# GpSimd makes the last quarter of the low half of weight units 3 to 14, and VectorE the first three quarters

## What was changed

For units 3 to 14 (twelve; unit 22, used whole, is outside the range), VectorE subtracts columns 0 to 1535 and GpSimd columns 1536 to 2047, each as soon as the high half is there. TensorE waits for both before the products that need the low half. GpSimd's three-column copies keep their place after the unit behind which VectorE empties that head's bank, so they now alternate with its subtractions. TensorE also waits for the identity matrix before it turns the gate rows.

```diff
+POOL_LOWS = [w for w in range(TOGETHER, INDEX["ux", HEADS - 1] + 1) if w not in WHOLE]
+POOL_FROM = 3 * BANK
...
-            for m in range(HEADS):
+            def keep_inputs(m):
                 pool.wait_ge(ext_ready, m + 1)
                 pool.tensor_copy(lasts[:, m, SAMPLES:SAMPLES + OLD], ext[:, COLS:EXT]).then_inc(last_inputs, 1)
+
+            for w in POOL_LOWS:
+                high, low = split_of(w)
+                part = slice(POOL_FROM, UNIT)
+                pool.wait_ge(*high_done(w))
+                pool.tensor_tensor(low[:, part], raw_of(w)[:, part], high[:, part].bitcast(F32), ALU.subtract).then_inc(pool_lo_ready, 1)
+                for m in range(HEADS):
+                    if w == EVAC_AFTER[m]:
+                        keep_inputs(m)
+            for m in range(HEADS):
+                if EVAC_AFTER[m] > POOL_LOWS[-1]:
+                    keep_inputs(m)
...
+            def wait_low(w):
+
+                pe.wait_ge(*low_done(w))
+                if w in POOL_LOWS:
+                    pe.wait_ge(pool_lo_ready, POOL_LOWS.index(w) + 1)
...
-                pe.wait_ge(*low_done(w))
+                wait_low(w)
...
             def turn_gate():
 
+                pe.wait_ge(ident_in, 16)
                 pe.wait_ge(gate_rows_ready, 2)
...
             def split_low(w):
                 high, low = split_of(w)
+                part = slice(0, POOL_FROM if w in POOL_LOWS else UNIT)
                 dve.wait_ge(*high_done(w))
-                dve.tensor_tensor(low, raw_of(w), high.bitcast(F32), ALU.subtract).then_inc(lo_ready, 1)
+                dve.tensor_tensor(low[:, part], raw_of(w)[:, part], high[:, part].bitcast(F32), ALU.subtract).then_inc(lo_ready, 1)
```

More of the change, by code:

```diff
@@ L262, in build @@
             sem("x_hi_ready"), sem("x_lo_ready"), sem("x_squared"), sem("squares_folded"))
+        pool_lo_ready = sem("pool_lo_ready")
         pairs_added, half_summed, eps_set = sem("pairs_added"), sem("half_summed"), sem("eps_set")
```

## The computation

```python
h = rmsnorm(x, norm_mix_g)
proj = einsum('btd,de->bte', h, w_in)         # u_x, u_gate, u_pool, 1024 columns each
xc, new_conv = causal_conv(u_x, ...)          # width 4
hs, h_last = rg_lru(xc, ...)                  # two gates per head, then a scan over the tokens
y_mix = concat([hs * gelu(u_gate), pool_mix(u_pool, ...)])
x = x + einsum('bte,ed->btd', y_mix, w_out)
f = relu(einsum('btd,df->btf', rmsnorm(x, norm_mlp_g), w_up))      # 2048 x 8192
x = x + einsum('btf,fd->btd', f * f, w_down)                       # 8192 x 2048
```

## The kernel as it stood

| what | us |
|---|---|
| median of three runs | 641.12 |
| the profiled execution's own time | 633.52 |
| its span (core 1, the slowest of the cores) | 631.7 |
| VectorE busy in 80 to 100, 100 to 120, 120 to 140 | 19.17, 19.21, 19.06 of 20 |
| TensorE busy in the same stretches | 16.74, 19.63, 20.00 of 20 |
| DMA share in the same stretches, then in 260 to 600 | 0.47, 0.50, 0.32, then 1.00 |
| one `split_low` of 128x2048 (L879), median in 40 to 190 | 2.284 |
| TensorE and its weight loads waiting in L516 for `raw_lo`, 40 to 190 | 4.5 and 5.5 |

### One profiled run, no edit

How to read it: one execution, slowest core, us unless ns; L and a number is a source line. 1 busy time by engine, 2 the same in 40 slices (tenths; PEclk the granted TensorE clock), 3 DMA queues, 4 the chain that set the end, 5 groups by cost and what they waited for, 6 DMA issues and landing times.

```text
span 631.7 us, 6431 instructions; the slowest of 8 cores (622.0 to 631.7 us)
## 1 busy us (share of the span) xinstructions
PE 587.7 (93%) x2504; PEld 358.9 (57%) x2504; DVE 508.8 (81%) x440; ACT 420.8 (67%) x338; POOL 64.6 (10%) x57
## 2 busy tenths in 40 slices
PE   3999979999899989999999999999999999998991
PEld 3887657776675545566556545545544545544450
DVE  4798999998887988979878778768777777777774
ACT  2954687668887768787676676676666666656562
POOL 1460000000110000040040041033000000000003
PEclk9999999999799999999999999999999999999996
DMA  8997743538699999999999999999999999999951
GB/s 255 336 320 251 250 134 95 172 133 277 224 282 307 332 346 344 344 346 316 335 348 340 340 343 321 342 339 339 343 342 339 334 340 347 340 335 338 341 183 36
DMA packets 28974, 185.24 MB, mean 293 GB/s; under 512 B 3183, under 2 KB 3471, under 8 KB 9224
## 3 DMA queue, kind: packets, MB, share of 16 engines
q1 hardware_dynamic: 27968, 182.04, 85.8%
q0 software_dynamic: 544, 1.60, 1.0%
q10 hardware_dynamic: 432, 1.20, 0.8%
HBM read 184.04 MB, written 0.78 MB: 293 GB/s over the span
## 4 chain that ended last, share of the span: by engine, by line
PE 41%; DMA 36%; DVE 13%; ACT 6%; issue 2%; ACTq 0%; POOL 0%; DVEq 0%
DMA raw<-w_down 25%; PE ps L489 10%; PE ps L484 9%; PE ps L486 9%; DMA raw<-w_up 8%; PE ps L546 5%; DVE raw_lo L879 4%; PE ps L510 3%; ACT w_hi L686 3%; DMA raw<-x_cols 2%; DVE x_lo L1113 2%; PE ps L516 2%; DMA windows<-windows 1%; DVE xc L998 1%; PE ps L558 1%
## 5 line engine op out<-in xcount | busy, mean ns | idle before, releaser
L879 DVE TENSOR_TENSOR raw_lo<-raw,w_hi 128x2048 fp32r<-128x2048 f32 x164 | 377.7, 2316 | 91.2 <-ACT w_hi L686 90.7
L686 ACT ACTIVATE w_hi<-raw 128x2048 fp32r<-128x2048 f32 x164 | 313.4, 1919 | 145.6 <-DMA raw<-w_down 73.3
L489 PE MATMUL ps<-raw_lo,f_hi 128*68 128x512 f32 x252 | 71.2, 404 | 7.6 <-DVE raw_lo L879 6.4
L489 PE MATMUL ps<-raw_lo,x_hi 128*68 128x512 f32 x256 | 70.3, 396 | 2.0 <-DVE raw_lo L879 1.8
L484 PE MATMUL ps<-w_hi,x_hi 128*68 128x512 f32 x256 | 69.9, 395 | 1.7 <-ACT w_hi L686 1.6
L484 PE MATMUL ps<-w_hi,f_hi 128*68 128x512 f32 x252 | 69.2, 396 | 1.9 <-ACT w_hi L686 1.7
L486 PE MATMUL ps<-w_hi,x_lo 128*68 128x512 f32 x256 | 69.5, 393 | 0.0
L486 PE MATMUL ps<-w_hi,f_lo 128*68 128x512 f32 x252 | 68.3, 393 | 0.0
L489 PEld LDWEIGHTS ps<-raw_lo,f_hi 128*68 128x68 f32 x252 | 30.6, 138 | 45.0 <-DVE raw_lo L879 32.3
L467 POOL TENSOR_TENSOR f_rows<-f_rows 68x512 f32<-68x512 f32 x16 | 33.2, 2102 | 195.9 <-ACT f_rows L750 195.9
L489 PEld LDWEIGHTS ps<-raw_lo,x_hi 128*68 128x68 f32 x256 | 33.9, 138 | 30.5 <-DVE raw_lo L879 10.3
(11 more groups left out here) (182 smaller groups left out, 590.1 us busy)
## 6 DMA issues: line engine op xcount, KB each, us to landing
raw<-w_up SPq DMA_DIRECT2D x64, 1024.0 KB, 19.5
raw<-w_down SPq DMA_DIRECT2D x63, 1024.0 KB, 25.9
raw<-w_in SPq DMA_DIRECT2D x16, 1024.0 KB, 6.6
raw<-w_out SPq DMA_DIRECT2D x16, 1024.0 KB, 8.8
raw<-w_ux SPq DMA_DIRECT2D x5, 1024.0 KB, 14.1
raw<-w_first SPq DMA_DIRECT2D x4, 768.0 KB, 13.8
raw<-x_cols SPq DMA_DIRECT2D x3, 1024.0 KB, 19.0
raw<-x_cols ACTq DMA_DIRECT2D x2, 512.0 KB, 13.6
```

Of the source, the lines that this page charges most:

```text
L489: mm = pe.matmul(ps[0:rows, bank + c, :], high, wl[:, c * BANK:(c + 1) * BANK], start=False, stop=last)
L686: act.activation(split_of(w)[0], raw_of(w), ACT.Copy).then_inc(hi_ready, 1)
L879: dve.tensor_tensor(low, raw_of(w), high.bitcast(F32), ALU.subtract).then_inc(lo_ready, 1)
```

## A guess before measuring

VectorE was taken to pace the front up to unit 12. Over ten units, 12 us lost less 5.7 us saved is about 6 us, cut to about 3 us for overlap, giving 644 us, range 637 to 649.

## Timing with the edit

Run time went up by 0.75%.

The kernel takes 644.3 us (median, 643.46 to 653.01) where the kernel before, timed beside it, takes 639.4 us: 4.9 us more, a ratio of 1.0075 with a 95% interval of 1.0048 to 1.0102. It is slower, by under 2%. (The times are medians of all executions; the ratios and their intervals leave out those in which one die ran at a lower clock, such as the one of 653.01 us.)

The account below looks back on a forecast made before the run.

Parts of the forecast that it names:

- VectorE paces the front, and what it loses reaches the end: From about 45 to 160 us VectorE sets the pace first, TensorE from unit 12; front losses reach the end.
- two waits for low halves: In the front, about 45 to 160 us: TensorE stands about 10 us in these waits.
- What is saved: VectorE's twelve splits: 0.57 us off each; ten, units 3 to 12, lie on the path, 5.7 us less.
- What is lost: VectorE beside GpSimd's 128x512 subtractions of about 1.62 us: each costs VectorE 1.2 us, 12 us over ten units.
- What hides: Some subtractions fall beside VectorE's waits or its one-source and PSUM operations: about 6 us lost becomes about 3 us.
- The way to the other side: In the front: loss mainly in scalar_tensor_tensor beside large additions, half hidden; most of the 5.7 us stays, 637 us.
- TensorE's extra wait and the wait for the identity matrix: On TensorE: these added waits cost nothing.

## Afterwards

### Why the prediction was right

The kernel took 644.3 us where 639.4 us were measured for the kernel before in the same runs. The forecast was 644, slower within 2%. The main cause of the 4.9 us is that a GpSimd subtraction of 128x512 holds up the VectorE instruction beside it for about 0.95 us, while the quarter that it takes over is worth 0.53 us. It is shown from both sides, beside 639.9 us for the kernel before: with GpSimd subtracting 8 columns in the place of 512, every wait kept, the kernel took 634.5 us; with VectorE doing all its work and GpSimd a subtraction of the same size beside it, 652.4 us.

**VectorE paces the front, and what it loses reaches the end: right.** The forecast was that VectorE sets the pace up to about unit 12 and that the stream of weights is full from 180 us on. TensorE's pooling product, at 164 us before, starts 5.4 us later, and the kernel ends 4.9 us later. With GpSimd at eight columns it starts 3.8 us earlier and the kernel takes 5.35 us less. That just the ten units 3 to 12 count, no run shows. One reading behind this step was wrong: the forecast had TensorE stand about 10 us in two waits for low halves. That adds the 4.5 us of its products to the 5.5 us of its weight loads, which wait for the same halves at the same time (the longer waits, of 3.3 and 3.7 us, both end at 92.59 us); TensorE stood 4.5 us.

**What is saved: right.** The forecast was 0.57 us per unit, a quarter of 2.28. The 128x1536 split takes 1.751 us, 0.53 us less; ten of them are 5.3 us. The kernel in which GpSimd subtracts eight columns gained 5.35 us by the medians, 4.7 us by the ratio (3.0 to 6.5), which agrees with ten and doesn't prove it.

**What is lost: right in kind, a term mis-sized.** The forecast took 1.2 us per subtraction, three quarters of GpSimd's 1.62 us. In the trace of the change the VectorE instruction beside a GpSimd subtraction is 0.88 to 1.10 us longer, 11.45 us in the twelve, and the first ten come to 9.6 us, not 12. The better number lay in the trace before: of the four scalar_tensor_tensors that took 8.07 us beside GpSimd early in the kernel, those beside GpSimd's 128x512 additions took 1.78 us in the place of 0.75, 1.03 us more, and the one beside a 128x1024 addition 2.96 us, 2.2 us more. The forecast's three quarters came from the sum of both sizes. GpSimd's recorded time is longer than what VectorE loses: 1.52 us where it lost 0.91.

**What hides: wrong in size.** The forecast then cut its loss of 6 us to 3, since some subtractions would fall beside VectorE's waits, its operations with one source or those on PSUM. On core 1 none was hidden: VectorE is busy over 19 of every 20 us from 60 to 140 us, and each of the twelve subtractions held one of its instructions, two tensor_scalars with one source in SBUF and a scan among them. An operation on PSUM does hide a subtraction, but that came about once in the 96 of the eight cores: on core 4 VectorE's product from PSUM kept its 0.68 us beside GpSimd, and only 0.26 us were lost by the instruction behind it.

**The number is in part luck.** The over-large term and the over-large discount nearly cancelled: 9.6 less 5.3 is 4.3 us for ten units, and the late norm (two products of TensorE that wait for the last sum of squares) adds up to 1 us on some cores. The forecast's 3 us were also added to 641.1 us, the earlier median of the kernel before; on the 639.4 us measured beside the change they give 642.4. The loss itself was 4.9 us where 3 us were forecast.

The Trainium skill, "SBUF — State Buffer", section "Who interferes with whom", says that VectorE and GpSimd share a pair of ports as an exclusive lock: an instruction with two SBUF inputs, or a tensor_scalar or copy in its two-port mode, blocks fully against a GpSimd instruction that reads SBUF. The trace agrees: the decay's tensor_scalar, one SBUF input and 0.43 us for 512 columns, was held for 0.95 us.

**The way to the other side** was that the loss belongs to other shapes and half of it is hidden, for 637 us. It is out: one subtraction in 96 was hidden in part, and shape didn't matter. That TensorE's extra wait and the wait for the identity matrix cost nothing held: the kernel in which GpSimd subtracts eight columns has both and is faster than before, and TensorE never stood idle until a GpSimd instruction ended.

### What to carry to other kernels

GpSimd was no free helper of a full VectorE here: what counts is not whether GpSimd is idle but what an instruction of its size costs the VectorE instruction next to it, here 0.95 us for 512 columns that VectorE does in 0.53 us. Look for a place in the old trace where both work at once and compare the instruction's minimum and maximum duration, shape by shape, before moving work. A discount for overlap with idle time needs idle time: at 95% busy there was none on core 1. A discount for operations that GpSimd doesn't hold up, here the one that reads PSUM, has to be counted place by place; it held for one subtraction in 96. Two waits for the same event on two queues of one engine are one wait, and are not to be added.

### What the runs showed of the hardware that was not expected

- The hold does not depend on the VectorE instruction's length. A product of 16 columns took 1.13 us in the place of 0.17 (with VectorE doing whole splits and GpSimd a subtraction beside them), a 27-column one 1.17 in the place of 0.19 (in the change). It grows with GpSimd's columns instead, on core 1: 2.2 us for 1024 (in the kernel before), 0.88 to 1.10 us for 512, 0.34 to 0.56 us for 256, so near 2 ns per column, less at 256.
- An operation with its second source in PSUM wasn't held up in the four places where one met a GpSimd subtraction. Beside a GpSimd subtraction of 512 columns (core 4 of the change) and beside one of 256 (cores 2, 5 and 7 of the kernel with the quarter in two halves) VectorE's product from PSUM took its usual 0.68 us.
- The wait goes the other way too. GpSimd's subtraction of 8 columns took between 0.20 and 0.65 us on core 1, and once 1.77 us. In the timeline of that kernel, core 1, one began at 89.74 us, inside VectorE's instruction of 89.59 to 90.28, and ended at 90.33; the longest began just behind a split of 1.76 us and ended with it:

```profile
89.59 0.69 DVE L1044 SCALAR_TENSOR_TENSOR decay<-mult,t_a 128x512 f32<-128x512 f32 x1
...
89.74 0.59 POOL L450 TENSOR_TENSOR raw_lo<-raw,w_hi 128x8 fp32r<-128x8 f32 x1 [8.66 <-ACT w_hi L713]
...
113.17 1.76 DVE L907 TENSOR_TENSOR raw_lo<-raw,w_hi 128x1536 fp32r<-128x1536 f32 x1 [0.60 <-ACT w_hi L713]
...
113.21 1.77 POOL L450 TENSOR_TENSOR raw_lo<-raw,w_hi 128x8 fp32r<-128x8 f32 x1 [7.16 <-ACT w_hi L713]
```

- A short idle of TensorE can cost a second time: on core 1 of the change it was 3.0 us without work, and then two norm matmuls took 1.06 to 1.20 us each, at a granted clock of 0.50 (52.6 to 54.4 us; the lower level, 1.2 GHz), in the place of 0.59 to 0.68 us in the kernel before at 1.00 (2.4 GHz). It did so on six of the eight cores.
